# Splitting one gate's weights into high and low parts, the low parts made by accumulating DMAs

**Profile.** The page is one execution under the profiler, slowest core; times in us unless marked ns, Lnnn a source line. Parts: engine busy times, 40 slices in busy tenths (PEclk is TensorE's granted clock), DMA queues, the critical chain, the costliest instruction groups (busy, mean ns, idle before and its releaser), DMA issues.

```text
span 220.4 us, 3799 instructions; the slowest of 8 cores (219.0 to 220.4 us)
## 1 busy us (share of the span) xinstructions
PE 209.2 (95%) x1428; PEld 175.8 (80%) x1428; DVE 186.1 (84%) x464; ACT 90.4 (41%) x153; POOL 1.8 (1%) x8
## 2 busy tenths in 40 slices
PE   8999998999999999999999999999999999979970
PEld 8988886888999997444549998999998888766860
DVE  0668999999995999999999999617579999989955
ACT  2557487800838413001010100224369764867440
POOL 1000000100000000000000000000000000000000
PEclk9999999999999999999999999999999999996997
DMA  5999999999999489899989999999999999960002
GB/s 131 327 294 313 323 331 339 340 326 335 328 300 274 157 221 260 274 259 311 295 241 260 266 278 280 258 280 399 303 326 344 333 333 331 320 242 12 3 0 95
DMA packets 16866, 58.63 MB, mean 266 GB/s; under 512 B 1872, under 2 KB 2256, under 8 KB 16848
## 3 DMA queue, kind: packets, MB, share of 16 engines
q1 hardware_dynamic: 16704, 58.13, 84.4%
q10 hardware_dynamic: 144, 0.26, 0.4%
HBM read 57.86 MB, written 0.52 MB: 265 GB/s over the span
## 4 chain that ended last, share of the span: by engine, by line
PE 46%; DVE 38%; DMA 7%; issue 3%; ACT 2%; SPq 2%; DVEq 0%; ACTq 0%
PE banks L1305 18%; PE banks L1277 8%; PE banks L1278 8%; PE banks L1279 8%; DMA raw<-in_w_units 7%; DVE rot L1041 5%; DVE rot L705 5%; DVE tree L705 4%; DVE ring_lo L705 2%; SPq L433 2%; PE banks L1376 2%; PE banks L1392 1%; DVE s_i L1061 1%; DVE rot L1029 1%; DVE tree L961 1%
## 5 line engine op out<-in xcount | busy, mean ns | idle before, releaser
L1305 PEld LDWEIGHTS banks<-hx,raw 128*128 128x128 f32 x576 | 65.0, 191 | 1.1 <-issue 0.9
L1305 PE MATMUL banks<-hx,raw 128*128 128x128 f32 (+1 forms) x576 | 65.7, 275 | 0.0
L705 DVE TENSOR_TENSOR ring_lo<-raw,ring_hi 128x1024 fp32r<-128x1024 f32 (+1 forms) x41 | 45.1, 1129 | 7.1 <-ACT ring_hi L486 6.6
L486 ACT ACTIVATE ring_hi<-raw 128x1024 fp32r<-128x1024 f32 (+1 forms) x41 | 38.4, 976 | 7.8 <-DMA raw<-in_x_slabs 3.8
L1317 PE MATMUL banks<-raw,hx 128*128 128x512 f32 x64 | 28.3, 597 | 0.0
L1317 PEld LDWEIGHTS banks<-raw,hx 128*128 128x128 f32 x64 | 11.9, 190 | 14.3 <-issue 14.1
L542 ACT ACTIVATE gelu_part<-gelu_part 128x128 f32<-128x128 f32 x4 | 1.2, 309 | 35.0 <-DVE gelu_part L1097 35.0
L1277 PE MATMUL banks<-wu_hi,ring_hi 128*128 128x512 f32 x32 | 12.6, 393 | 0.8 <-DVE ring_lo L705 0.8
L1278 PE MATMUL banks<-wu_lo,ring_hi 128*128 128x512 f32 x32 | 12.5, 390 | 0.0
L1279 PE MATMUL banks<-wu_hi,ring_lo 128*128 128x512 f32 x32 | 12.5, 389 | 0.0
L1041 DVE TENSOR_TENSOR_SCAN rot<-small,rot 128x128 f32<-128x128 f32 x32 | 12.4, 458 | 0.0
(11 more groups left out here) (189 smaller groups left out, 362.4 us busy)
## 6 DMA issues: line engine op xcount, KB each, us to landing
raw<-in_w_units SPq DMA_DIRECT2D x87, 512.0 KB, 9.6
rows_x<-in_x_rows SPq DMA_DIRECT2D x8, 512.0 KB, 18.4
raw<-in_x_blocks SPq DMA_DIRECT2D x4, 512.0 KB, 19.9
raw<-in_x_slabs SPq DMA_DIRECT2D x3, 512.0 KB, 12.5
hx<-in_x_ext SPq DMA_DIRECT2D x1, 520.0 KB, 21.7
b_c<-in_b_blk SPq DMA_DIRECT2D x1, 512.0 KB, 8.2
post_row<-in_post_norm SPq DMA_DIRECT2D x1, 512.0 KB, 7.8
ple_row<-in_ple_norm SPq DMA_DIRECT2D x1, 512.0 KB, 8.8
```

Source lines behind the costliest of these rows:

```text
L486: S.activation(hi[:, cols], raw_piece(piece), ACT.Copy).then_inc(hi_done, 1)
L705: return V.tensor_tensor(o, a, b, op)
L1305: last = M.matmul(o[:, cols], w[:, at_k:at_k + P], moving(k), start=(k == 0), stop=(k == k_count - 1))
```

**Timings so far.**

| what | us |
|---|---|
| median of 3 runs (lowest, highest) | 221.57 (221.41, 221.71) |
| the profiled execution's own time | 222.19 |
| its span on the slowest core | 220.4 |
| PE busy | 209.2 (95%) |
| DVE busy | 186.1 (84%) |
| ACT busy | 90.4 (41%) |
| POOL busy | 1.8 (1%) |
| high parts on ACT (L486), 41 instructions | 38.4, mean 976 ns |
| low parts on DVE (L705), 41 instructions | 45.1, mean 1129 ns |
| weight units by DMA, 87 | median 9.6 from issue to landing |

**Reference program.**

```python
h = rms_norm(x, pre_norm[i])
proj = jnp.einsum('bld,de->ble', h, w_in[i])
u_ssm, g_ssm, xc, bc, cc, g_conv, r_ssm, r_conv = jnp.split(proj, split_pts, axis=-1)
...
merged = jax.nn.sigmoid(r_ssm) * y_a + jax.nn.sigmoid(r_conv) * y_b
o = jnp.einsum('bld,de->ble', merged, w_o[i])
x = x + rms_norm(o, post_norm[i])
e = jnp.einsum('blk,kd->bld', p[i], w_ple[i]) * jax.nn.sigmoid(
    jnp.einsum('bld,de->ble', x, w_ple_gate[i]))
x = x + rms_norm(e, ple_norm[i])
```

**Modification.** The `rc` product becomes a split one, and `h` is split with it. For each of the eight `rc` units ScalarE writes the high part and then minus the high part, and a DMA on the Pool queue adds the raw unit onto the latter, which gives the low part. The ring of the tail's split units has 9 slots in place of 7, and their splits stand one unit earlier. Three loads of rows for the norms (`post_row`, `ple_row`, `x_own`) are issued later. Three of the four output groups move by one unit, the last by a pair of units. Two column norms use a shorter polynomial (constants changed with it), and the short run of products before the last gate has four in place of three. Some buffers lie elsewhere.

```diff
-    RAW, RING, TAIL_RING = 14, 4, 7
+    RAW, RING, TAIL_RING = 14, 4, 9
-    RMS_SCALE = 0.375
-    WARM_UP, IN_WAIT = 22, 3
+    RMS_SCALE = 0.273285
+    WARM_UP, IN_WAIT = 22, 4
...
-                if u == ("glu", 0):
+                if u == ("ple", 0, 0):
                     sp.wait_ge(state_ready, KS)
                     sp.dma_start(post_row[:], post_norm.partition_broadcast(P)).then_inc(rows_loaded, 16)
-                if u == ("co", 0, 2):
+                if u == ("gate", 0, 2):
                     sp.dma_start(ple_row[:], ple_norm.partition_broadcast(P)).then_inc(rows_loaded, 16)
-                if u == ("co", 1, 0):
+                if u == ("ple", 1, 0):
                     sp.dma_start(x_own[:], x_nat).then_inc(rows_loaded, 16)
...
-                    if before[0] in SPLIT:
+                    if before[0] == "rc":
+                        wait_gate_low(sp, before)
+                    elif before[0] in SPLIT:
                         wait_lo(sp, before)
...
             V.memset(c_cols[:], 0.0).then_inc(c_zeroed, 1)
+            for n, u in enumerate(gate_units):
+                _, lo = hi_lo(u)
+                pool.wait_ge(rc_minus_done, n + 1)
+                V.dma_start(lo.bitcast(f32), slot(u)[:], accum_op=ALU.add).then_inc(rc_low_done[n], 16)
...
+            def minus_hi(u):
+                n = gate_units.index(u)
+                hi, lo = hi_lo(u)
+                wait_raw(act, u)
+                if n >= EARLY:
+                    wait_used(act, gate_units[n - EARLY])
+                elif n >= 4:
+                    wait_side(act, ("v", G // 4 - 1))
+                else:
+                    wait_used(act, ("x", NPRIOR))
+                    wait_side(act, ("e_t", G // 4 - 1))
+                S.activation(hi, slot(u)[:], ACT.Copy).then_inc(rc_hi_done, 1)
+                act.wait_ge(rc_hi_done, n + 1)
+                S.activation(lo, hi.bitcast(f32), ACT.Copy, scale=-1.0).then_inc(rc_minus_done, 1)
...
+            act.wait_ge(hx_ready, 1)
+            wait_used(act, ("x", NPRIOR))
+            S.activation(hx_hi[:], hx[:, :, HALO:TX], ACT.Copy).then_inc(hx_hi_done, 1)
             for b in range(8):
                 powers_out(b)
             for b in range(8):
                 v_out(b)
+                if b in (3, 7):
+                    minus_hi(gate_units[b // 4])
             silu_gc(1)
+            for u in gate_units[2:EARLY]:
+                minus_hi(u)
             wait_main(act, ("gs", 0))
             S.activation(flat(sgs[:]), ps(("gs", 0)), ACT.Silu).then_inc(sgs_ready, 1)
+            minus_hi(gate_units[EARLY])
...
+            dve.wait_ge(hx_hi_done, 1)
+            V.tensor_tensor(hx_lo[:], hx[:, :, HALO:TX], hx_hi[:].bitcast(f32), ALU.subtract).then_inc(hx_split, 1)
             c_blocks()
...
-                yield ts(c, a, -0.5 * RMS_SCALE * RMS_SCALE, ALU.mult)
-                yield stt(b, o, a, o, ALU.mult, ALU.mult)
-                yield stt(b, b, -10.0 / 3.0, b, ALU.add, ALU.mult)
-                yield stt(o, b, 5.0, o, ALU.add, ALU.mult)
-                yield stt(b, o, c, o, ALU.mult, ALU.mult)
-                yield stt(o, b, 1.5, o, ALU.add, ALU.mult)
+                yield stt(a, o, a, o, ALU.mult, ALU.mult)
+                stt(b, a, -4.244913303814371, a, ALU.add, ALU.mult)
+                yield stt(c, a, -0.9041567578535628, a, ALU.add, ALU.mult)
+                yield stt(o, b, 5.27246465847167, o, ALU.add, ALU.mult)
+                yield stt(o, c, 1.7088872095281746, o, ALU.add, ALU.mult)
...
-            native_rows("rc", {})
-            native_rows("rs", {(0, 2): first_outputs, (1, 2): lambda: outputs(1)})
-            channel_units("bc", 0, KD, {4: lambda: outputs(2)})
+            pe.wait_ge(hx_split, 1)
+            for half in range(2):
+                o = opened(("rc", half))
+                for kk in range(KD // 2):
+                    natural_unit(("rc", half, kk), o, hx_hi, hx_lo, KD)
+            native_rows("rs", {(0, 3): first_outputs, (1, 3): lambda: outputs(1)})
+            channel_units("bc", 0, KD, {5: lambda: outputs(2)})
             for pair in range(KD // 2):
                 for name in ("xc", "cc"):
                     for i in range(2):
                         channel_unit((name, 2 * pair + i), own_and_halo, KD, TX)
-                    if (name, pair) == ("xc", 0):
+                    if (name, pair) == ("cc", 0):
                         outputs(3)
```

More of the change, by code:

```diff
@@ L123, in build_block @@
     PIECES += [(u, None) for u in UNITS if u[0] in TAIL]
+    gate_units = [u for u in UNITS if u[0] == "rc"]
     tail_units = [u for u in UNITS if u[0] in TAIL]
@@ L138, in build_block @@
         raw = [at(f"raw{i}", 4 * i, [P, 1024]) for i in range(RAW)]
-        RING_KB = [56, 64, 72, 80, 164, 88, 96]
-        ring_hi = [at(f"ring_hi{i}", RING_KB[i], [P, 1024], f32r) for i in range(TAIL_RING)]
-        ring_lo = [at(f"ring_lo{i}", RING_KB[i] + 4, [P, 1024], f32r) for i in range(TAIL_RING)]
+        HI_KB = [56, 64, 72, 80, 164, 88, 96, 160, 108]
+        LO_KB = [60, 68, 76, 84, 168, 92, 100, 104, 112]
+        ring_hi = [at(f"ring_hi{i}", HI_KB[i], [P, 1024], f32r) for i in range(TAIL_RING)]
+        ring_lo = [at(f"ring_lo{i}", LO_KB[i], [P, 1024], f32r) for i in range(TAIL_RING)]
+        hx_hi = at("hx_hi", 80, [P, KD, NT], f32r)
+        hx_lo = at("hx_lo", 84, [P, KD, NT], f32r)
+        EARLY = 7
+        EARLY_KB = [56, 64, 72, 164, 176, 184, 132]
+        early_hi = [at(f"early_hi{i}", EARLY_KB[i], [P, 1024], f32r) for i in range(EARLY)]
+        early_lo = [at(f"early_lo{i}", EARLY_KB[i] + 4, [P, 1024], f32r) for i in range(EARLY)]
         wu_hi = at("wu_hi", 88, [P, KD, SSM_W], f32r)
@@ L149, in build_block @@
         s_i = [at(f"s_i{i}", 102 + 4 * i, [P, 4, NT]) for i in range(2)]
-        og = at("og", 104, [P, D])
-        sig_e = at("sig_e", 108, [P, D])
+        og = at("og", 180.5, [P, D])
         sg = at("sg", 114, [P, KD, NT])
@@ L193, in build_block @@
         b_c = at("b_c", 160, [P, 2, KS, P])
-        xt_hi = at("xt_hi", 180.5, [P, KD, NT], f32r)
+        xt_hi = at("xt_hi", 196.5, [P, KD, NT], f32r)
         xt_lo = at("xt_lo", 172, [P, KD, NT], f32r)
@@ L210, in build_block @@
         e_val = at("e_val", 176, [P, D])
+        sig_e = e_val
         e_gain = at("e_gain", 184.5, [P, D])
@@ L290, in build_block @@
         sig_ready = sem("sig_ready")
+        hx_hi_done = sem("hx_hi_done")
+        hx_split = sem("hx_split")
+        rc_hi_done = sem("rc_hi_done")
+        rc_minus_done = sem("rc_minus_done")
+        rc_low_done = [sem(f"rc_low_done{i}") for i in range(KD)]
         y_read = sem("y_read")
@@ L331, in hi_lo @@
                 return flat(wu_hi[:, cols, :]), flat(wu_lo[:, cols, :])
+            if u[0] == "rc":
+                n = gate_units.index(u) % EARLY
+                return early_hi[n][:], early_lo[n][:]
             return ring_hi[ring_slot(u)][:], ring_lo[ring_slot(u)][:]
@@ L353, in wait_lo, with wait_gate_low @@
             engine.wait_ge(lo_done, split_count[u])
+        def wait_gate_low(engine, u):
+            engine.wait_ge(rc_low_done[gate_units.index(u)], 16)
         def wait_used(engine, u):
@@ L482, in hi_upto @@
                         else:
-                            wait_used(act, ("x", NPRIOR))
+                            wait_used(act, gate_units[-1])
                             if n >= RING:
@@ L593, in _ @@
                 v_out(b)
+                if b in (3, 7):
+                    minus_hi(gate_units[b // 4])
             silu_gc(1)
+            for u in gate_units[2:EARLY]:
+                minus_hi(u)
             wait_main(act, ("gs", 0))
             S.activation(flat(sgs[:]), ps(("gs", 0)), ACT.Silu).then_inc(sgs_ready, 1)
+            minus_hi(gate_units[EARLY])
             sigmoid_gate("rc", 0)
             sigmoid_gate("rc", 1)
+            sigmoid_gate("rs", 0)
             gelu(0)
-            sigmoid_gate("rs", 0)
+            sigmoid_gate("rs", 1)
             gelu(1)
-            sigmoid_gate("rs", 1)
             gelu(2)
@@ L618, in _ @@
             xc_copy(2)
-            hi_tail("co", 0, 1)
+            hi_tail("co", 0, 2)
             last_tap(2)
-            hi_tail("co", 0, 2)
+            hi_tail("co", 0, 3)
             conv_hi(2)
             xc_copy(3)
-            hi_tail("co", 0, 3)
+            hi_tail("so", 0, 0)
             last_tap(3)
-            hi_tail("so", 0, 0)
+            hi_tail("so", 0, 1)
             conv_hi(3)
-            hi_tail("so", 0, 1)
+            hi_tail("co", 1, 0)
             act.wait_ge(columns_loaded, 16)
@@ L634, in _ @@
             last.then_inc(glu_sig, 1)
-            hi_tail("co", 1, 0)
+            hi_tail("co", 1, 1)
             act.wait_ge(y2_done, 1)
@@ L643, in _ @@
             merged_hi(1)
-            hi_tail("ple", 1, 0)
+            hi_tail("gate", 0, 1)
             def square_o(half):
@@ L651, in _ @@
             square_o(0)
-            hi_tail("gate", 0, 0)
```

(30 more changed lines are left out.)

**After the run.** Run time went up by 6.3%.

The changed kernel takes 235.5 us against 221.57 us: a ratio of 1.063, with a 95% interval of 1.061 to 1.065. In some executions the cores of one die run at a lower TensorE clock and the time is longer; every ratio and reading here leaves those cores out, and the last two experiments are read on cores of the other die, 4 to 7, alone.

The account below looks back on a forecast made before the run. TensorE was taken to bound the changed stage, with the tail following it. From 221.57 us, 2.8 for the split product and 0.6 for the norm chains came off, giving 218.2 us, range 215.5 to 223.0.

Parts of the forecast that it names:

- Three float32r products are cheaper than one native product: In the r_conv gate, sixteen products at 0.18 us less each take 2.8 us off TensorE.
- The first transfers fit: In the r_conv gate, DMA moves 159 GB/s against 325 in the tail, leaving room for the first 512 KB transfers.
- the sum: Whole kernel: 221.57 us less 2.8 for the split and 0.6 for the norms, giving 218.2 us.
- Later transfers compete with weight loads: In the r_conv gate, later 512 KB transfers compete with loads up to 14 units ahead; no time was charged.
- The strongest way to a slower time: At rc, serial 4 us transfers land the last low part near 106 us, total about 228 us; slower had chance 0.24.
- The short norm chains save 0.6 us: In the two norm chains, each loses two small dependent steps, an estimated 0.3 us per chain.
- The outputs move by more than the gain: At the last outputs, one pair of cc units later, two of about 1.8 us, exceeds the 2.8 us gained.
- More ring slots let VectorE start the tail's splits earlier: In the tail, nine ring slots let VectorE start earlier, so the 2.8 us reach the end.
- the 3.4 us of the forecast: Whole kernel: the predicted gain, 2.8 us from the split product and 0.6 us from the norm chains.

Follow-up runs that it names:

- the last two experiments: Changed kernel with plain copies and weight loads held, time not read; changed kernel without adding transfers, old order of tail splits, median 216.0 us against 217.55.

**Why the prediction was wrong.**

The main cause: **the eight adding transfers bring a low part every 3.80 us, and TensorE uses one every 1.36 us.** With them left out, so that TensorE read minus the high part in place of the low part, and nothing else changed, the kernel took 220.3 us instead of 235.5: they are 15.2 us, more than the whole loss of 13.9.

- *Three float32r products are cheaper than one native product (predicted 2.8 us).* Right. With the transfers left out the split was worth 3.1 us against the native product in the same surroundings (220.3 and 223.4 us), and the product took 11.0 us in place of 13.7.

- *The first transfers fit, since the DMA engines moved 159 GB/s where they begin and 325 GB/s in the tail.* This step failed: the sum had no term for the transfers, and they cost 15.2 us. It read the room in 7 us where the engines were busy 0.49 of the time; in the stretch where TensorE uses the low parts, loads had kept them busy 0.91 to 0.94 before the change. And it priced an adding transfer as 512 KB of ordinary traffic. A packet took the DMA engines 0.295 us with the addition and 0.144 us as a plain copy on the same queue, and with the weight loads held back the adding transfers filled the engines at 198 GB/s and came 2.47 us apart. Even so they are slower than the 1.36 us that TensorE takes for a unit. The Trainium skill, "Collectives: The Full Stack", section "The bandwidth ceiling: the fold count and why AG ≠ RS ≠ AR", says of reduce steps that adding halves the rate because it needs two source reads, not because the sum costs cycles. The trace agrees with the factor (0.295 against 0.144 us); which of the two causes it, no run here shows.

- *Later transfers compete with weight loads that run up to 14 units ahead, so at no price.* The loads didn't give way: 512 KB per 3.80 us is 138 GB/s, an estimate, about half of the 275 GB/s that the engines moved meanwhile. Beside the weights the spacing was 3.80 us when adding and 2.56 us when copying; away from them it was 2.47 us when adding, and TensorE waited for no copy at all. The Trainium skill, "DMA: Bandwidth & Descriptors", section "SWDGE vs HWDGE vs iDMA", says that each DMA engine takes turns between the queues of Pool and those of the other issuers. The trace agrees so far as the two streams share the engines; the turns themselves aren't in it. Holding the weights back wasn't a way out: the kernel took 234.7 us, since later stages then waited for weights.

- *The strongest way to a slower time: 4 us per transfer, last low part near 106 us, 228 us in all.* This was the mechanism that came true, with a chance of 0.24 for all slower outcomes. It was short by 7.5 us. The last low part was used from 109.55 us, not 106, and its unit ran 2.7 us in place of 1.36 because TensorE's granted clock was 0.50 by then on the slowest core, where all this is read: the second gate half was done 12.25 us later than before. The rest of the change then cost 1.75 us where a saving of 0.6 had been counted. 12.25 + 1.75 = 14.0, near the 13.9 of the whole (235.5 - 221.6).

- *The short norm chains save 0.6 us.* About right by themselves. From the second half's gain product to the scaled residual it is 1.68 us instead of 1.92, and the last chain takes 1.34 instead of 1.59: 0.5 us together.

- *The outputs move by more than the gain, so TensorE won't wait for the scan there.* Right: with the transfers left out it waited at none of the four groups.

- *More ring slots let VectorE start the tail's splits earlier, so the gain reaches the end.* Wrong. Starting one unit earlier put VectorE 1.77 us into a wait for a high part that ScalarE makes only after the convolution's last tap, and 1.44 us into a wait for the next, ahead of the convolution's own low part, and TensorE then waited 0.45 and 0.68 us. With the native product put back and the rest of the change kept, the kernel took 223.4 us against 221.65: the rest is a loss of 1.75 us. With the transfers left out, putting the old order of splits back took another 1.55 us off (medians of cores 4 to 7, 216.0 against 217.55). So nearly all of the 1.75 us is the order. Why the 0.5 us of the norms don't show beside it stays open; the interval of the 1.75 us, 1.15 to 2.24, is too wide to tell.

With the transfers left out and the old order, cores 4 to 7 span 3.3 us less than in the kernel before, run beside it (medians of 216.0 and 219.3), near the 3.4 us of the forecast: the sum was right in all but the price of the transfers and the order of the splits.

**What to carry to other kernels.**

Price a transfer that adds by what it takes of the DMA engines, about twice a copy of the same bytes here, and then by who else is on those engines; free GB/s is not the measure, and the spacing has to be set against the consumer's time per unit. Read the room in the stretches in which the transfers will run, not only in the one in which they begin. When ScalarE and VectorE work in pairs on the same units, moving the order one unit earlier needs both sides to reach that unit before the step that others wait for.

**What the runs showed of the hardware that was not expected.**

- The 16 DMA engines are full at 198 GB/s when they add from SBUF to SBUF by themselves, and move 415 GB/s when plain copies on the Pool queue run beside weight loads. The latter is well above the 325 GB/s that weight loads alone moved in the tail at a share of 1.00.
- On each of the eight cores of the changed kernel TensorE's granted clock fell to 0.50 for a time while it waited for low parts, but not at the same point, though the waits were alike: from about 99 to 113 us on the slowest core (after 15 us with 7.85 busy), from 91 to 101 on core 3, and only from 109 on core 2. On core 3 it was back at 1.00 while TensorE still waited 2.2 us for each of two units. With the plain copies, whose waits were 0.75 to 0.98 us per unit on the slowest core, it stayed at 1.00 on all eight, though TensorE was busy only 3.1 to 3.2 us of each 5 there. What decides when it falls isn't settled by these runs. On the slowest core the low clock cost the last unit about 1.4 us; the units before lost nothing by it, since the low parts came about 3.8 us apart at either level.
